# Full 128x128 transposes for a block's rows of x and its inner features, both in the middle of gate and up

**Profiler page.** The page is one execution under the profiler, slowest core; times in us unless marked ns, Lnnn a source line. Parts: engine busy times, 40 slices in busy tenths (PEclk is TensorE's granted clock), DMA queues, the critical chain, the costliest instruction groups (busy, mean ns, idle before and its releaser), DMA issues. The chain is left out here.

```text
span 1502.7 us, 23087 instructions
## 1 busy us (share of the span) xinstructions
PE 1378.5 (92%) x6936; PEld 631.6 (42%) x6937; DVE 751.1 (50%) x1442; ACT 483.2 (32%) x771; POOL 127.3 (8%) x176
## 2 busy tenths in 40 slices
PE   4999998999988999999999899899999698998992
PEld 2655553445443233333333344488744232332330
DVE  2699999977763221222111553367647352232324
ACT  3201010144314442433232340266523143253322
POOL 0000000001221010010010300000003000000011
PEclk9999999899988999999999999899999799999996
DMA  9645481738059999699734500230093799999944
GB/s 348 224 149 186 173 306 50 285 115 294 29 215 372 393 397 390 241 336 323 287 126 157 201 1 0 42 72 2 2 358 131 277 345 396 396 374 398 396 173 164
DMA packets 163844, 342.73 MB, mean 228 GB/s; under 512 B 9120, under 2 KB 34320, under 8 KB 163792
## 3 DMA queue, kind: packets, MB, share of 16 engines
q1 hardware_dynamic: 146464, 298.03, 54.9%
q0 software_dynamic: 7440, 25.43, 4.7%
q10 hardware_dynamic: 9888, 18.62, 3.6%
HBM read 311.80 MB, written 30.24 MB: 228 GB/s over the span
## 5 line engine op out<-in xcount | busy, mean ns | idle before, releaser
L1600 PE MATMUL PS<-WR,XT 128*64 128x512 f32 x1760 | 414.8, 615 | 27.7 <-DVE WR L1736 18.1
L1600 PEld LDWEIGHTS PS<-WR,XT 128*64 128x64 f32 x1760 | 127.7, 141 | 264.3 <-issue 208.7
L1669 ACT ACTIVATE WR<-WR 128x2048 f32 x90 | 168.9, 1906 | 153.3 <-issue 144.7
L1748 DVE TENSOR_TENSOR HID<-PS,SIL 128x256 f32<-128x256 f32 x55 | 23.4, 425 | 365.6 <-ACT SIL L1680 363.6
L1614 PE MATMUL PS<-WR,HTT 128*64 128x512 f32 x880 | 201.0, 599 | 1.9 <-DVE HTT L1824 1.4
L1251 PE MATMUL PS<-HT,RING 128*128 128x512 f32 (+1 forms) x480 | 159.2, 494 | 0.6 <-DVEq L1375 0.5
L1736 DVE COPY WR<-WR 128x2048 f32 x90 | 108.2, 1229 | 95.8 <-DMA WR<-in_moe_w 38.9
L1399 DVE SCALAR_TENSOR_TENSOR AR<-AR,cols 128x783 f32 (+3 forms) x131 | 122.6, 936 | 0.0
L1251 PEld LDWEIGHTS PS<-HT,RING 128*128 128x128 f32 x480 | 90.9, 190 | 67.0 <-issue 61.1
L1399 DVE SCALAR_TENSOR_TENSOR ROWS<-AR,cols,ROWS 128x783 f32<-128x783 f32 (+2 forms) x123 | 115.1, 936 | 0.0
L1981 PE MATMUL PS<-RING,HT 128*128 128x512 f32 x224 | 99.5, 601 | 4.0 <-DVE HT L525 2.7
(11 more groups left out here) (260 smaller groups left out, 1410.4 us busy)
## 6 DMA issues: line engine op xcount, KB each, us to landing
WR<-in_moe_w SPq DMA_DIRECT2D x192, 1024.0 KB, 15.0
RING<-in_w_mod SPq DMA_DIRECT2D x24, 2048.0 KB, 15.0
moe_out<-YO ACTq DMA_DIRECT2D x110, 128.0 KB
RING<-in_conv_pw SPq DMA_DIRECT2D x16, 512.0 KB, 5.3
moe_out<-HT SPq DMA_DIRECT2D x16, 512.0 KB, 8.4
RING<-in_attn_w_qkv SPq DMA_DIRECT2D x3, 2048.0 KB, 12.5
ROWS<-rows_of_layer SPq DMA_DIRECT2D x11, 512.0 KB, 6.1
RING<-in_conv_pw SPq DMA_DIRECT2D x2, 2048.0 KB, 10.6
```

The source lines that it names most:

```text
L1600: ins = pe.matmul(PUV[g * SUB:(g + 1) * SUB, :], XT[:, k, :], W13[:, :, k, g * (FE // 2):(g + 1) * (FE // 2)], start=(k == 0), stop=(k == ...
L1669: return nc.scalar.activation(to, src, ACT.Copy)
L1748: nc.vector.tensor_tensor(HID[:, :], PUV[:, FE // 2:FE], SIL[:, :], ALU.mult).then_inc(hid_ready[L], 1)
```

**Old kernel.**

| what | value |
|---|---|
| time, median of 3 runs | 1502.29 us (1499.95 to 1503.15) |
| span of the profiled execution | 1502.7 us |
| TensorE (PE) busy in the span | 1378.5 us, 92% |
| VectorE (DVE), ScalarE (ACT) busy | 751.1 us, 483.2 us |
| gate and up: products, line 1600 | 1760, 414.8 us |
| down: products, line 1614 | 880, 201.0 us |
| copies of w1 halves on ACT, line 1669 | mean 1906 ns |
| copies of w3 and w2 halves on DVE, line 1736 | mean 1229 ns |
| DVE copy of 128x256 of x, line 1740 | mean 415 ns |
| DVE copy of 128x512 out of PSUM elsewhere, line 2237 | mean 686 ns |

**Computes.**

```python
def expert_block(args):
    e, tok, g = args
    xb = ht[tok]
    hid = jax.nn.silu(xb @ w1[e]) * (xb @ w3[e])
    return (hid @ w2[e]) * g[:, None].astype(ht.dtype)
```

**Modification.** Rows of x and inner features are turned with whole 128x128 transposes, four for x and two for the inner features, and both turns stand at one place, between the halves of gate and up. `XT` and `HTT` are laid out so that what a transpose leaves is copied in one contiguous piece. VectorE alone copies x, after `up_done` of the block that reads the old one and ahead of its product with the activation. The two stores of a block's output become one.

```diff
-            XT = shared("XT", [P, KT, SUB])
+            XT = shared("XT", [P, KT // 2, 2, SUB])
-            HTT = shared("HTT", [P, FE // P, SUB])
+            HTT = shared("HTT", [P, 2, FE // P // 2, SUB])
...
-            PUV, PHB, PYO = PS[:, 0, :], PS[:, 1:3, 0:2 * SUB], PS[:, 5, :]
-            PXT = [PS[:, 3 + c, 0:4 * SUB] for c in range(2)]
+            PUV, PHB, PYO = PS[:, 0, :], PS[:, 1, 0:2 * P], PS[:, 5, :]
+            PXT = PS[:, 3, :]
...
                     for k in range(KT // 2):
-                        for h in range(2):
-                            rows = slice(h * SUB, (h + 1) * SUB)
-                            ins = pe.transpose(PXT[h][:, k * SUB:(k + 1) * SUB], XG[rows, k * P:(k + 1) * P],
-                                               ident[rows, rows])
+                        ins = pe.transpose(PXT[:, k * P:(k + 1) * P], XG[:, k * P:(k + 1) * P], ident)
                     ins.then_inc(xg_turned[L], 1)
...
                     for k in range(2):
-                        for g in range(2):
-                            rows = slice(g * SUB, (g + 1) * SUB)
-                            ins = pe.transpose(PHB[:, g, k * SUB:(k + 1) * SUB], HID[rows, k * P:(k + 1) * P],
-                                               ident[rows, rows])
+                        ins = pe.transpose(PHB[:, k * P:(k + 1) * P], HID[:, k * P:(k + 1) * P], ident)
                     ins.then_inc(hid_turned[L], 1)
...
                     pe.wait_ge(xTa[L], b + 1)
-                    pe.wait_ge(xTb[L], b + 1)
                     pe.wait_ge(hid_ready[L], b)
-                    up(load, lambda: turn_hid(b - 1))
-                    turn_x(b + 1)
+
+                    def half_way():
+                        turn_hid(b - 1)
+                        turn_x(b + 1)
+
+                    up(load, half_way)
                     pe.wait_ge(hT_ready[L], b)
...
-                    for c in range(2):
-                        act.dma_start(yd[L][rows, c * 512:(c + 1) * 512], YO[c * SUB:(c + 1) * SUB, :]).then_inc(
-                            y_out[L], 16)
+                    act.dma_start(yd[L][rows, :].rearrange("t (c n) -> c t n", c=2), YO[:, :]).then_inc(y_out[L], 16)
...
                     take_hid(b - 1)
                     silu(b, True)
-                    x_low(b + 1)
                     up_next(load, b)
...
-                def x_high(b):
+                def take_x(b):
+                    if not isinstance(b, int) or b:
+                        dve.wait_ge(up_done[L], b)
                     dve.wait_ge(xg_turned[L], b + 1)
-                    nc.vector.tensor_copy(XT[:, 4:8, :], PXT[1].rearrange("p (k n) -> p k n", k=4)
-                                          ).then_inc(xTb[L], 1)
+                    nc.vector.tensor_copy(XT[:, :, :, :].rearrange("p k h n -> p (k h n)"), PXT).then_inc(xTa[L], 1)
...
                 def block_step(b, again_):
                     before, load = expert_of(dve, b - 1), expert_of(dve, b)
+                    take_x(b + 1)
                     hid(b, True)
-                    x_high(b + 1)
                     up_next(load, b)
```

More of the change, by code:

```diff
@@ L373, in build @@
         xTa = both("xTa_ready")
-        xTb = both("xTb_ready")
         up_done = both("up_done")
@@ L1534, in _ @@
                     sp.dma_start(ROWS[:, 0, :], a["norm_f"].partition_broadcast(P)).then_inc(gates_in[L], 16)
-                rows = sp.compute_val(n * 32)
+                rows = sp.compute_val(n * 16)
                 sp.wait_ge(y_out[L], rows)
@@ L1556, in _ @@
                 if L == 1:
-                    pool.wait_ge(y_out[L], early * 32)
+                    pool.wait_ge(y_out[L], early * 16)
                     pool.wait_ge(dst_known[L], 1)
@@ L1564, in _ @@
                                                 ).then_inc(choices_in[LT], 16)
-                pool.wait_ge(y_out[L], n * 32)
+                pool.wait_ge(y_out[L], n * 16)
                 pool.sem_inc(act_step, 1)
@@ L1599, in up @@
                         for g in range(2):
-                            ins = pe.matmul(PUV[g * SUB:(g + 1) * SUB, :], XT[:, k, :],
+                            ins = pe.matmul(PUV[g * SUB:(g + 1) * SUB, :], XT[:, k % 4, k // 4, :],
                                             W13[:, :, k, g * (FE // 2):(g + 1) * (FE // 2)], start=(k == 0), stop=(k == KT - 1),
@@ L1613, in down @@
                             at = k * D + c * 512
-                            ins = pe.matmul(PYO[c * SUB:(c + 1) * SUB, :], HTT[:, k, :], W2[:, at:at + 512],
+                            ins = pe.matmul(PYO[c * SUB:(c + 1) * SUB, :], HTT[:, k % 2, k // 2, :], W2[:, at:at + 512],
                                             start=(k == 0), stop=(k == FE // P - 1), tile_position=(0, c * SUB))
@@ L1624, in _ @@
                 pe.wait_ge(xTa[L], 1)
-                pe.wait_ge(xTb[L], 1)
                 up(0, lambda: None)
@@ L1669, in copy @@
                     return nc.scalar.activation(to, src, ACT.Copy)
[L1671 to L1674, removed]
                 def silu(b, again_):
@@ L1684, in take_hid @@
                     act.wait_ge(hid_turned[L], b + 1)
-                    nc.scalar.activation(HTT[:, :, :].rearrange("p (g k) n -> p g (k n)", g=2), PHB,
+                    nc.scalar.activation(HTT[:, :, :, :].rearrange("p k g n -> p (k g n)"), PHB,
                                          ACT.Copy).then_inc(hT_ready[L], 1)
@@ L1691, in y_store @@
                         if again_:
-                            act.wait_ge(y_out[L], b * 32)
+                            act.wait_ge(y_out[L], b * 16)
                         nc.scalar.activation(YO[:, :], PYO, ACT.Copy).then_inc(ya_ready[L], 1)
                     act.wait_ge(ya_ready[L], b + 1)
-                    for c in range(2):
-                        act.dma_start(yd[L][rows, c * 512:(c + 1) * 512], YO[c * SUB:(c + 1) * SUB, :]).then_inc(
-                            y_out[L], 16)
+                    act.dma_start(yd[L][rows, :].rearrange("t (c n) -> c t n", c=2), YO[:, :]).then_inc(y_out[L], 16)
                 def up_next(load, b):
@@ L1709, in down_next @@
                         place(act, copy, L, load, home, 2, (0,), w2_placed_low)
-                x_low(0)
                 silu(0, False)
-                x_low(1)
                 up_next(expert_of(act, 0), 0)
@@ L1764, in y_gated @@
                     if again_:
-                        dve.wait_ge(y_out[L], b * 32)
+                        dve.wait_ge(y_out[L], b * 16)
                     nc.vector.tensor_tensor(YO[:, :], PYO, GT[:, :], ALU.mult).then_inc(ya_ready[L], 1)
-                x_high(0)
+                take_x(0)
                 hid(0, False)
-                x_high(1)
+                take_x(1)
                 up_next(expert_of(dve, 0), 0)
@@ L1823, in _ @@
                 dve.wait_ge(hid_turned[L], last + 1)
-                nc.vector.tensor_copy(HTT[:, :, :].rearrange("p (g k) n -> p g (k n)", g=2), PHB).then_inc(
+                nc.vector.tensor_copy(HTT[:, :, :, :].rearrange("p k g n -> p (k g n)"), PHB).then_inc(
                     hT_ready[L], 1)
```

**Effect.** Change in run time: +12.8%.

The changed kernel takes 1695.61 us (1689.65 to 1699.3) against 1502.72 us before, a ratio of 1.1277 with a 95% interval of 1.1248 to 1.1305: slower by 193 us, far outside the range that was given. The profiled execution of the changed kernel spans 1695.3 us.

What follows compares the result with a forecast made beforehand. The prediction took TensorE, nearly always busy in the blocks of both expert layers, as the bound. It summed -2 + 4 + 2 as near +3 us and forecast 1505.5 us, range 1496 to 1513.

Steps and rivals of the forecast that it cites:

- the likeliest case: For the whole kernel, slower by over 0.2%, given a chance of 0.45, the largest of the three.
- The single store lies off the path but for the end of each layer.: At the store of a block's output: claimed off the path except at each layer's end, with no size given.
- terms of -2, +4 and +2 us: Over the kernel: merged turning excursion -2, added waits at changes of expert +4, earlier demand for third block's rows +2.
- The added wait at a change of expert: Next gate and up waits 0.16 us more for copies of w1 and w3, in up to 30 changes, up to 5 us.
- The merged excursion of TensorE into turning: In each expert block, one excursion of about 0.92 us replaces two of 0.96 together; 2 us back over 55 blocks.
- The earlier demand for the third block's rows: In each expert layer, the third block's rows are wanted earlier, which may cost 1 us a layer.
- The rival that was named: Whole-array turns need no drain on one side, saving about 0.15 us a block, 1497 us; faster by over 0.2% had 0.23.

**Why the prediction was wrong.**

It gave 1505.5 us (1496 to 1513) and 0.45 for slower by over 0.2%; 1695.61 us were measured, 192.9 us over the kernel before. The direction of the likeliest case was right by luck: nearly all of the loss comes from a cause that had no term in the sum.

**The main cause.** The two stores of a block's output, each 64 rows of 512 elements, had become one, written as 2 by 64 by 512. With its outermost dimension of 2 the transfer ran on two of the 16 DMA engines: in 4 us in which such a store was under way DMA was 0.13 busy and moved 52 GB/s, half of that weights. In the block looked at it released its buffer about 15 us after its issue ended, where TensorE goes from one block's turn to the next in 11.26 us when nothing waits. There is one buffer, `YO`, so the next output waited, 241.5 us in all, and behind it on the in-order ScalarE and VectorE the copies of weights and of turned features that TensorE needs. Ahead of down TensorE idled 112.3 us against 1.9 before, ahead of gate and up 53.0 against 27.7, and down's products were busy 242.0 us against 201.0, some of them at a lowered clock. With two plain stores put back and all else changed the kernel took 1506.47 us; with the single store alone in the kernel before, 1701.8 us. With one store of the same 256 KB with 128 as its outermost dimension in the second layer, and two plain stores in the first, the kernel took 1504.08 us; with two stores there with 2 as their outermost dimension, 1598.86 us.

The Trainium skill, "DMA: Bandwidth & Descriptors", section "Why a DMA increments its semaphore by 16 and not by 1", states that a transfer uses the largest number of engines up to 16 that divides the slowest dimension of both its patterns, dimensions of size 1 left out. For 128 partitions to 2 by 64 by 512 that is 2, and this case's traces agree: 2.1 engines busy, and on ScalarE's queue 30 packets under 512 B fewer in each block, as two stores that end on 16 engines each have 32 such packets and one that ends on two has 2. The shapes tried in the second layer agree too: 16 packets fewer in each block with one store of 128 by 512, and 28 fewer with two of 2 by 32 by 512.

**The step that failed.** "The single store lies off the path but for the end of each layer." The single store was given no term in the sum, and no row was read for the time until a store lands. It lies on the path: `YO` waited 31 times for its landing, and with two stores put back 189.1 of the 192.9 us were gone. Even the issue did not shrink: 1024 ns for the one against 490 for each of the two. The shape stood in the diff; what it does to the transfer was not asked, nor what waits for the landing.

**The other terms.** These are judged without the single store, in the kernel with two stores put back, which took 1506.47 us against 1503.34 before: 3.1 us more by the medians, 1.0012 to 1.0040 of the time. Added up as written, the forecast's terms of -2, +4 and +2 us make +4, not the +3 that the forecast used. The added wait at a change of expert was put at 0.16 us for each of 30, taken as 4 us in all: it held, as TensorE's loads waited 54.1 us for copies of weights against 50.5, 3.6 us more. The merged excursion of TensorE into turning was put at 0.92 us against 0.96 for the two, 2 us saved over 55 blocks: in the block of the changed kernel that was looked at it measured 0.95, which would save 0.5 us, an estimate from that one block. The earlier demand for the third block's rows was put at 2 us for both layers: no such wait is seen, as the loads that turn these rows begin 0.17 us after those of the inner features in both layers (at 468.88 and 1200.48 us), as they do in later blocks. So the near hit of the sum for this part is owed in part to two misses that cancel.

**The rival that was named** (whole-array turns need no drain on one side, 1497 us) did not occur: the excursion has its full cost.

**What to carry to other kernels.**

When two transfers are merged into one, look at the outermost dimension of what is written as well as of what is read; here a rearrangement that put a 2 there left 2.1 of 16 DMA engines busy in the 4 us looked at, the others idle. A DMA share that stands flat at a small number of engines (0.13 here) while a queue is not empty is how this looks in a profile. A store is off the path only as long as it lands before its buffer is wanted again: compare the landing with the period of the loop, beside the other traffic, before counting only its issue.

**What the runs showed of the hardware that was not expected.**

The narrow store also met the weights' loads on its two engines. Beside a full stream of weights it moved only 0.12 MB in 8.9 us (743.6 to 752.5 us), and 0.14 MB in the next 6. The weights came later too: VectorE waited 73.2 us for their landing in the changed kernel and 29.4 with two stores put back. How much of this is sharing engines and how much a later start of the loads is not shown. The clock added to the loss: after a 4 us wait TensorE ran at 0.52 for 3 us, and over the execution the mean granted clock was 0.924 against 0.964. The issue of a store has a price by its shape: 343 ns for 128 by 512, 490 ns for 64 rows at twice their pitch, 1024 ns for 2 by 64 by 512.
